# Sample-state stores issued from ScalarE's queue instead of SyncE's

**Profile.** How to read it: one execution, slowest core, us unless ns; L and a number is a source line. 1 busy time by engine, 2 the same in 40 slices (tenths; PEclk the granted TensorE clock), 3 DMA queues, 4 the chain that set the end, 5 groups by cost and what they waited for, 6 DMA issues and landing times.

```text
span 2479.4 us, 44735 instructions; the slowest of 8 cores (2453.3 to 2479.4 us)
## 1 busy us (share of the span) xinstructions
PE 2181.3 (88%) x15298; PEld 1459.3 (59%) x15298; DVE 1014.8 (41%) x2402; ACT 585.5 (24%) x1302; POOL 237.2 (10%) x378
## 2 busy tenths in 40 slices
PE   3898989979979786777579799999999999999995
PEld 1666667656656554554246466666666666666564
DVE  0242112645654444344546753233323242323278
ACT  0101111333344242425322421111010101010135
POOL 1210002212211000000100000000000000000100
PEclk9898989989989888888579999999999999999998
DMA  9473233456365363622674344444444444444603
GB/s 158 73 109 69 52 86 73 118 130 141 111 150 129 103 132 84 135 80 86 145 199 78 69 85 70 74 72 77 77 73 73 77 77 71 75 77 77 111 26 113
DMA packets 122967, 236.50 MB, mean 95 GB/s; under 512 B 10210, under 2 KB 94306, under 8 KB 115202
## 3 DMA queue, kind: packets, MB, share of 16 engines
q0 software_dynamic: 41024, 144.40, 34.7%
q1 hardware_dynamic: 81730, 89.24, 11.9%
HBM read 333.75 MB, written 44.24 MB: 152 GB/s over the span
## 4 chain that ended last, share of the span: by engine, by line
PE 71%; DMA 16%; DVE 5%; issue 4%; ACT 2%; SPq 1%; POOL 0%; DVEq 0%; ACTq 0%; POOLq 0%
PE ps L660 18%; PE ps L669 14%; DMA C_s<-arena 7%; PE ps L443 7%; PE ps L449 7%; PE ps L397 5%; PE ps L381 4%; DMA retS_s<-arena 4%; PE ps L621 4%; PE ps L646 3%; PE ps L684 2%; PE ps L681 2%; DMA arena<-xt_pre 2%; DMA n_p<-arena 1%; PE ps L428 1%
## 5 line engine op out<-in xcount | busy, mean ns | idle before, releaser
L660 PE MATMUL ps<-arena 128*128 128x384 bf16 (+1 forms) x3072 | 452.6, 310 | 0.0
L660 PEld LDWEIGHTS ps<-arena 128*128 128x128 bf16 x3072 | 300.6, 98 | 150.8
L669 PE MATMUL ps<-arena 128*128 128x384 bf16 (+1 forms) x2304 | 339.5, 310 | 2.9 <-issue 2.9
L669 PEld LDWEIGHTS ps<-arena 128*128 128x128 bf16 x2304 | 225.0, 98 | 117.4 <-issue 4.4
L449 PE MATMUL ps<-arena 128*128 128x256 bf16 (+1 forms) x2304 | 293.6, 285 | 0.2
L449 PEld LDWEIGHTS ps<-arena 128*128 128x128 bf16 (+1 forms) x2304 | 225.4, 101 | 53.2 <-issue 14.8
L1401 ACT ACTIVATE arena<-ps 128x384 f32<-128x384 f32 (+1 forms) x192 | 88.2, 459 | 705.9 <-PE ps L660 705.9
L1177 DVE TENSOR_TENSOR arena<-arena 128x384 bf16<-128x384 f32 (+1 forms) x192 | 99.8, 520 | 354.0 <-ACT arena L1401 354.0
L443 PE MATMUL ps<-arena 128*128 128x384 bf16 (+1 forms) x1536 | 239.6, 311 | 0.0
L1190 DVE TENSOR_TENSOR arena<-arena,ps 128x384 f32<-128x384 f32 (+1 forms) x288 | 148.4, 515 | 197.3 <-PE ps L669 159.1
L443 PEld LDWEIGHTS ps<-arena 128*128 128x128 bf16 x1536 | 145.4, 98 | 78.2 <-issue 9.4
(11 more groups left out here) (189 smaller groups left out, 2164.8 us busy)
## 6 DMA issues: line engine op xcount, KB each, us to landing
arena<-w_ff_t POOLq DMA_DIRECT2D x128, 512.0 KB, 5.2
arena<-w_in_t POOLq DMA_DIRECT2D x48, 1024.0 KB, 10.7
arena<-st_ret SPq DMA_DIRECT2D x64, 256.0 KB, 3.1
retS_s<-arena SPq DMA_DIRECT2D x64, 256.0 KB, 3.3
arena<-st_C SPq DMA_DIRECT2D x64, 256.0 KB, 3.0
C_s<-arena SPq DMA_DIRECT2D x64, 256.0 KB, 3.4
arena<-xt_own SPq DMA_DIRECT2D x8, 1040.0 KB, 14.1
arena<-w_out_t POOLq DMA_DIRECT2D x16, 512.0 KB, 9.6
```

Of the source, the lines that this page charges most:

```text
L660: ins = e.matmul(PF.t[b][:, 0:nn], W[:, kt, :], X1T[:, kt, t0:t0 + nn], start=(kt == 0), stop=(kt == 15))
L669: ins = e.matmul(PF.t[b][:, 0:nn], W[:, fl, (dt % 2) * 128:(dt % 2) * 128 + 128], HT[:, s % 2, fl, t0:t0 + nn], start=(fl == 0), stop=(fl ...
```

**Starting point.**

| | before |
|---|---|
| median of 3 runs (lowest to highest) | 2474.68 us (2474.08 to 2479.12) |
| the profiled execution's own time | 2481.15 us |
| its span, slowest core (core 5) | 2479.4 us |
| spans of all cores | 2453.3 to 2479.4 us |
| TensorE busy | 2181.3 us (88%) |
| ScalarE busy | 585.5 us (24%) |
| chain that ended last | PE 71%, DMA 16%; of it `C_s` stores 7%, `retS_s` stores 4%, `n_p` stores 1% |

**Task.**

```
proj = x @ w_in                         # q, k, v, gate of 4 retention and 4 mLSTM heads
retention head:  S = g * S + k^T v      # o = q S
mLSTM head:      C = sd * C + sw k^T v  # n likewise, h = q C / max(|q n|, e^-m)
mix = concat(norm(o) * silu(g), norm(h) * sigmoid(g)) @ w_out
x1  = LN(alpha x + mix)
x2  = LN(alpha x1 + relu(x1 w1)^2 w2 + (p w_pe) * sigmoid(x1 w_pg))
returned: x2, and S, C, n, m of every prompt and of every sample
```

**Modification.** The store of a sample state leaves SyncE's program. ScalarE issues it, as soon as the state is updated and its bf16 slot is free, just ahead of its own copy of that state. The two waits of `snb` change places. SyncE keeps the loads, with the same waits, and the stores of the final states.

```diff
         def snb(hh, t):
             sl = smp_slot(hh, t)
             g = hh * 16 + t
-            e.wait_ge(*PA.emptied("outer", hh, t))
             if g >= NSLOT:
                 e.wait_ge(*read_done(g - NSLOT))
+            e.wait_ge(*PA.emptied("outer", hh, t))
+            dst = o_retS_s if hh < 4 else o_C_s
+            e.dma_start(out=dst[t, hh % 4].rearrange("(j p) v -> p j v", p=128), in_=SST[sl][:]).then_inc(sst_out[sl].done("sst", hh, t), 16)
             e.copy(SNB[sl][:], SST[sl][:]).then_inc(act_step.done("snb", hh, t), 1)
...
-        def store_state(g):
-            hh, t = g // 16, g % 16
-            sl = g % NSLOT
-            dst = o_retS_s if hh < 4 else o_C_s
-            e.wait_ge(*PA.emptied("outer", hh, t))
-            e.dma_start(out=dst[t, hh % 4].rearrange("(j p) v -> p j v", p=128), in_=SST[sl][:]).then_inc(sst_out[sl].done("sst", hh, t), 16)
...
                 if g + NSLOT - 1 < 128:
                     load_state(g + NSLOT - 1)
-                store_state(g)
```

**Estimate beforehand.** The prediction took SyncE's order of loads and stores to bound the head stages. Savings of 34, 10 and 6 us, less 10 us for ScalarE, gave about 40 us faster: 2435 us, range 2402 to 2466.

**Effect.** The kernel now needs 1.2% less time.

| | before | changed |
|---|---|---|
| runs in the ratio | 2474.08 to 2479.12 us | 2444.17 and 2447.26 us |
| ratio to before, 95% interval | 1 | 0.988 (0.9856 to 0.9903) |
| spans of the 8 cores, profiled execution | 2453.3 to 2479.4 us | 2417.1 to 2442.6 us |

The change made the kernel 1.2% faster, about 30 us. In some executions the cores of one die show a lower granted clock whatever the kernel; such slow runs (two of the changed kernel's four, 2664.63 and 2741.28 us, at 0.80 to 0.84 of full clock) are left out of every ratio and median here. The gap between the two profiled spans, 37 us, is larger than 30 because the profiled execution of before, 2481.15 us, was above its median of 2474.4 us. So differences between the two profiles come out some 7 us larger than those between the times.

A forecast was written before the change was run, and what follows sets the result against it.

The forecast's parts named there:

- the border term: At the head borders, TensorE's 56.9 us of waits on core 5 would shrink by a factor of 0.6, saving 34 us.
- the charge for ScalarE: On ScalarE, 128 store issues cost 54 us, mostly in idle time; 10 us charged for those ahead of copies TensorE awaits.
- SyncE's program order: In the head stages, loads wait for the previous store's landing and the next store stands behind, delaying final states; 2435 us predicted.
- the 10.5 us of the final store stays: At the head border near 946 us, the final store's landing time of 10.5 us would remain unchanged.
- The rival that the prediction named: At borders, weight loads keep landings slow, stores and loads stretch one another, ScalarE's issues delay work: about 2490 us; slower 0.09.
- The sample updates: In the head stages, TensorE's 26.5 us of waits on sample updates would fall by perhaps 10 us.
- The clock: In slices where TensorE stands the clock is lower; an estimated 6 us was counted for this.

**Why the prediction was right, and where its terms were off.**

The prediction was 2435 us, 40 us faster, between 2402 and 2466 us; the kernel ran 30 us faster (2444.17 and 2447.26 us, ratio 0.988, 0.9856 to 0.9903). The mechanism was right. That the sum came out near has some luck in it: the border term and the charge for ScalarE were each about 10 us too high, and the two errors offset each other.

**The main cause, as predicted: SyncE's program order.** Each load of a sample state waited for the previous sample store to land and the next store stood behind that load, so SyncE fell behind and the finished prompt state of a head left late; the next head may not begin before it has landed (this is the border between two heads). In the four retention heads the finished state waited 18 to 20 us for its store before and 6 to 7 us after the change (means of 8 cores). Three measurements show it. With the stores left in SyncE's queue and only put ahead of the loads, the kernel ran at 0.9862 of before (0.9839 to 0.9886): the order alone brings the gain, and what ScalarE or a second queue adds is at most a few us. With only the final states' stores taken out of SyncE's queue the seven stages that end at a border took 710.5 us in all, against 734.3 us before and 710.3 us with the whole change (means of 8 cores, in profiles): about 24 us are the final states' earlier issue. And the last head, with no border behind it, kept its 91 us in that kernel and took 80 us with the whole change: 11 us are the sample states themselves. These two parts are read in a profile of before that was some 7 us slower than its median, so they add up to 35 us and not to 30.

**The border term: 34 us predicted, 24 us measured, and the step that failed was "the 10.5 us of the final store stays".** The prediction read one border, near 946 us on core 5: it let the final store leave 12 us earlier, kept its landing time, and applied the gain, as a factor of 0.6, to all 56.9 us that TensorE waited at borders on that core. On that core those waits fell by 21.3 us, to 35.6 us. At the border that was read the issue came 18.7 us earlier within its stage, more than predicted, but it moved into the time of a 1 MB weight load that GpSimd issues in the last chunk. The landing, 11.8 us from the first issue to the next head's copy, became 21.5 us, and 9 us remained. Over all borders (mean of 8 cores) the final stores left 53 us earlier and their landings grew by 29 us. A retention head's final store, which landed in 3.5 us before, now takes 9.7 us (medians of core 5); with that weight load issued behind the border it took 4.5 us. The Trainium skill's page "DMA: Bandwidth & Descriptors", section "Queues, rings and completion order", says that each transfer engine takes packets in turn from all queues that have work; the stretched landing agrees. The mistake was to take a landing time from a quiet moment and keep it for a moment that the change itself made busy. It was also luck that the border chosen stood for the rest: before, its final state waited 20.2 us for its store, on the other seven cores 4.8 to 8.1 us at the same head, and 19 of the 24 us came at the four retention heads, where every core had such a backlog.

**The rival that the prediction named was half true.** It held that slow landings come from weight loads and stay, so that the borders hardly move. Slow landings do come from them and did stay: with that one load moved behind the border the output projection began 19 us earlier on average, in the kernel before and in the changed one alike. But the gain of the change was 35 us there with and without the load, so contention did not cancel it. In the retention heads the load's cost moved from the sample stores, which SyncE waited for, to the final store.

**The sample updates: 10 us predicted, 11 to 13 us measured.** Of 26.5 us that TensorE waited for them on core 5, 13.4 us were left, and the last head stage became 11 us shorter (mean of 8 cores). Right in size; that it would show almost only in the last head was not said. Of the 26.5 us, 19.6 lay behind 1140 us. That this is because no projection work fills TensorE's time there is likely, but was not tested.

**ScalarE's price: 10 us charged, none seen.** The issue takes 0.38 us, 128 times; putting the copy ahead of it gave 0.9846 of before (0.9829 to 0.9863), not apart from the changed kernel, and the output projection began no earlier (1211.2 against 1207.9 us). In the last stretch of head work TensorE waited 1.2 us in all for these copies (core 5).

**The clock: 6 us estimated.** Core 5's mean granted clock rose from 0.931 to 0.937 of 2.4 GHz, but TensorE's busy time for the same work hardly moved, 2181.3 and 2181.0 us on core 5 and 2182.0 and 2179.6 us as a mean of 8 cores. So at most some 2 us of this term show, and no run isolated it.

**What to carry to other kernels.**

When one engine issues both loads and stores in program order, look for a wait on a landing in front of an issue whose data has long been ready; here putting the store ahead of the load in the same queue was worth nearly as much as moving it to another engine (0.9862 and 0.988, not apart in the noise). The engine that takes a transfer over has an order too. Price the earlier transfer with what runs at its new time, not with its old landing: of 53 us of earlier issue 29 were lost to slower landings, all at borders with a weight load beside the store. And when a transfer gates the next stage, see which bulk load can wait until it has landed, because that gain came on top (0.9777 with both, against 0.988).

**What the runs showed of the hardware.**

A smaller store did not land sooner here. These are the landing lines of final mLSTM stores of the kernel before, core 5: first `C_p`, 256 KB each, then the `n_p` pieces, 0.5 KB each, written from one element per partition (us from issue to landing).

```profile
DMA to landing us min/median/max: 4.8/5.0/9.4
```

```profile
DMA to landing us min/median/max: 7.0/10.7/13.6
```

The 0.5 KB pieces, issued 0.5 and 1 us behind the 256 KB in the same queue, landed later and set the mLSTM borders; in the changed kernel, beside the weight load, they took up to 20.5 us on core 5. How much of this is their layout and how much their place behind the larger store is not shown, and whether another layout would shorten the border was not tried.
